# Three blocks of recurrence decays ahead of the first softmax exponentials, and a memory value block ahead of the first transposes

## The chip, the cores and the metric

The kernel runs on one core of one Trainium2 chip. The metric is the device time of one launch in microseconds (us), over several executions; the kernel before has a median of 713.94 us of three (712.97 to 714.98). One further execution was recorded by the hardware profiler, and every row below is from that one.

Engine names: PE is TensorE, ACT is ScalarE, DVE is VectorE, POOL is GpSimd, SP is SyncE, which here only starts transfers.

## The reference

One encoder layer on 512 tokens of width 1024, all in float32. The part that matters is the token mixer and what stands beside it:

```python
proj = x @ w_in                                   # q | k | v | lru_x | lru_gate
...
scores = jnp.einsum('bcqkgd,bcjkd->bkgcqj', qc, kb) * (HEAD_DIM ** -0.5)
m = jnp.maximum(jnp.max(scores, axis=-1, keepdims=True), sink_l)
p = jnp.exp(scores - m)
probs = p / (jnp.sum(p, axis=-1, keepdims=True) + jnp.exp(sink_l - m))
out = jnp.einsum('bkgcqj,bcjkd->bcqkgd', probs, vb)
...
log_a = -LRU_C * r * jax.nn.softplus(-lru_lambda)
a = jnp.exp(log_a)
mult = jnp.sqrt(jnp.maximum(-jnp.expm1(2.0 * log_a), 0.0))
_, h = lax.associative_scan(combine, (a, mult * (i * xc)), axis=1)
y_lru = jax.nn.gelu(gate) * h
...
k = (mem @ wk).reshape(B, M, MEM_HEADS, MEM_HEAD_DIM)
v = (mem @ wv).reshape(B, M, MEM_HEADS, MEM_HEAD_DIM)
```

Before the mixer there is a layer norm; after it come the output projection with residual and layer norm, a cross attention on 256 memory tokens (which uses `k` and `v` above), and a mixture of 16 experts with two experts for each token. The memory's `v = mem @ wv` depends on nothing in the layer, so the kernel computes it inside the attention, as work that fills TensorE.

## The kernel before, in words

The kernel is written by hand in one block per engine: each engine runs its own list of instructions in the order of the code, and engines meet only at semaphores. Tokens are in 4 tiles of 128 (t = 0 to 3), the recurrence's 512 features in 4 blocks of 128 (ft = 0 to 3), the weights in pieces that SP loads into a staging buffer of two halves. ACT writes the high part of a piece (`split_hi`, L698) into a ring of three pieces, and DVE the low part (`split_lo`, L1108). A float32 product is three TensorE matmuls (L1670 to L1672).

PSUM has 8 banks. `psum_groups` (L123) numbers every group of matmuls; group g goes into bank g mod 8 and waits until group g - 8 has been read. The order of TensorE's attention steps is the table `ATTENTION` (L115), which both `psum_groups` and TensorE's block walk through: `mv q` is a quarter of the memory values (48 matmuls of 256 columns, in two groups), `S t` the scores of a token tile (L1754), `PT t` the transposes of its probabilities (L1680), `O t` its output (L1772), `out t` the first part of its output projection.

In this stage each engine does the following.

- PE: mv 0, S 0, S 1, PT 0, mv 1, mv 2, S 2, O 0, PT 1, mv 3, O 1, S 3, PT 2, O 2 and so on.
- ACT: `mem_values(0)` (L854, reads mv 0 out of PSUM), `soft_exp(0)` (L814 and L818: eight exponentials and one more), `split_hi` of the last memory piece (L698), `decays(0)` to `decays(3)` (L801 a tanh, L803 an exponential), `soft_exp(1)`, `mem_values(1)`, `prob_T(0)` (L825, reads PT 0), four square roots of the recurrence's gains (L867), `split_hi` of the first output piece, `mem_values(2)`, `att_split(0)` (L833), `prob_T(1)`, `soft_exp(2)`.
- DVE: `soft_max(0)` (L1244 to L1249: mask, maxima), `soft_norm(0)` (L1254 to L1256), `soft_max(1)`, `split_lo` of the last memory piece, `lru(0)` to `lru(3)` (L1277 to L1279, from the decays to what is under the square root), `soft_norm(1)`, `split_lo` of the first output piece, `att_out(0)` (L1263, reads O 0), `lru_scan(0)` (L1284 to L1286), `soft_max(2)`, and then on in the same manner to `att_out(3)` and `att_lo_t(3)` (L1270).

`soft_exp(t)` waits for `soft_max(t)`, `soft_norm(t)` for `soft_exp(t)`, PT t for `soft_norm(t)`, `prob_T(t)` for PT t, O t for `prob_T(t)`, and `att_out(t)` for O t. `lru(ft)` waits for `decays(ft)`, the square root ft for `lru(ft)`. `decays(ft)` itself waits only for the gates, which are done before `mem_values(0)`. The pieces of the memory values 1 and 2 are split before the scores begin. ACT's functions come in tables: where the next function is in another table, a table load (ACT_TABLE_LOAD) stands ahead of it.

Of the kernel before, what the change touches and what calls it, by code (L numbers as in the profile page):

```python
# [28 lines left out]
FT = D_LRU // P  # L29
# [56 lines left out]
def constants():  # L86
# [25 lines left out]

ATTENTION = [("mv", 0), ("S", 0), ("S", 1), ("PT", 0), ("mv", 1), ("mv", 2), ("S", 2), ("O", 0), ("PT", 1),  # L115
             ("mv", 3), ("O", 1), ("S", 3), ("PT", 2), ("O", 2), ("out", 0), ("PT", 3), ("out", 1), ("O", 3),
             ("out", 2), ("sq1", 0), ("out", 3), ("sq0", 0), ("sq", 0)]

# [4 lines left out]
def psum_groups():  # L123
# [6 lines left out]
    g += [("rope", n) for n in range(5)] + [("vwin", 0), ("vwin", 1)]  # L130
    for name, t in ATTENTION:
        g += {"sq1": [("sqF", 1)], "sq0": [("sqF", 0)], "sq": [], "out": [("out", 0, t, 0)], "O": [("O", t)]}.get(
# [50 lines left out]
def encoder_layer(nc, A, consts, rots, y_out):  # L183
# [4 lines left out]
    for n, (name, _, _) in enumerate(pieces):  # L188
        first_piece.setdefault(name, n)
# [16 lines left out]
    with ctx:  # L206
        def sb(name, shape, dt=F32):
            return ctx.enter_context(nc.sbuf_tensor(name, shape, dt))
# [31 lines left out]
        mv = sb("mv", [P, NT, 2])  # L240
# [180 lines left out]
        def bank(g):  # L421
            return psum[:, G[g] % 8, :]

        def wait_full(eng, g):

            eng.wait_ge(psum_full[G[g] % 8], G[g] // 8 + 1)
# [9 lines left out]
        def free(ins, g):  # L436

            ins.then_inc(psum_read[G[g] % 8], 1)
# [47 lines left out]
        def _(eng):  # L486
# [6 lines left out]
            def load_piece(w):  # L493
                _, parts, width = pieces[w]
                if w in EARLY:
                    if w in EARLY_AFTER:
                        eng.wait_ge(w_lo, 2 * EARLY_AFTER[w] + 2)
                    n = 2048 // len(parts)
                    for h, part in enumerate(parts):
                        eng.dma_start(scr[:, EARLY[w], h * n:(h + 1) * n].rearrange("p (k n) -> p k n", n=width),  # L500
                                      part.rearrange("(k p) n -> p k n", p=P)).then_inc(early_in[w], 16)
                    return
                for h in range(2):
                    nth = STAGED.index(w)
                    if nth > 0:

                        eng.wait_ge(w_lo, 2 * STAGED[nth - 1] + h + 1)
                    eng.dma_start(stage[:, h, :].rearrange("p (k n) -> p k n", n=width),
                                  parts[h].rearrange("(k p) n -> p k n", p=P)).then_inc(stage_in[h], 16)
# [180 lines left out]
        def _(eng):  # L690
            def split_hi(w):

                for h in range(2):
                    wait_landed(eng, w, h)
                    if w >= RING:

                        wait_full(eng, last_use(w - RING))
                    eng.activation(wring[:, w % RING, 0, h * 1024:(h + 1) * 1024], landed(w, h),  # L698
                                   ACT.Copy).then_inc(w_hi, 1)
# [100 lines left out]
            def decays(ft):  # L800
                eng.activation(th[:, ft, :], ra[:, ft, :], ACT.Tanh, scale=sp[:, 6, ft:ft + 1]).then_inc(decay, 1)  # L801
                eng.wait_ge(decay, 2 * ft + 1)
                eng.activation(ra[:, ft, :], ra[:, ft, :], ACT.Exp, scale=sp[:, 7, ft:ft + 1]).then_inc(decay, 1)  # L803

            def soft_exp(t):

                b = t % 2
                eng.wait_ge(row_max, t + 1)
                if t >= 2:
                    for k in range(2):  # L810
                        wait_full(eng, ("PT", t - 2, k))
                for h in range(HEADS):
                    par, hp = h % 2, h // 2
                    i = eng.activation(prob[:, b, h, :], bank(("S", t, par))[:, hp * P:(hp + 1) * P], ACT.Exp,  # L814
                                       bias=nmx[:, b, h:h + 1], scale=HD ** -0.5, accum_out=psm[:, b, h:h + 1])
                    if hp == 3:
                        free(i, ("S", t, par))
                eng.activation(esk[:, b, :], esk[:, b, :], ACT.Exp).then_inc(exp_done, 1)  # L818
# [31 lines left out]
            def mem_values(q):  # L850

                for m in range(MT):
                    wait_full(eng, ("mv", q, m))
                    i = eng.activation(mvv[:, m, q * 256:(q + 1) * 256], bank(("mv", q, m))[:, 0:256], ACT.Copy)  # L854
                    free(i, ("mv", q, m))

            mem_values(0)
            soft_exp(0)
            split_hi(mv0 + RING)
            for ft in range(FT):  # L860
                decays(ft)
            soft_exp(1)
            mem_values(1)
            prob_T(0)
# [802 lines left out]
        def _(eng):  # L1667
# [158 lines left out]

            for name, t in ATTENTION:
                if (name, t) == ("S", 0):
# [258 lines left out]
```

## Time and profile before

| what | value |
| --- | --- |
| median of three executions | 713.94 us (712.97 to 714.98) |
| the profiled execution, its own time | 711.89 us |
| its span, first to last instruction | 710.1 us |
| outside the span | 1.79 us |
| busy share: PE, DVE, ACT, POOL | 85%, 56%, 42%, 10% |
| mean granted TensorE clock | 0.940 of full speed |

A busy share is a mean over the whole launch. The stage that the change touches is a short one, from about 138 us (the last reads of mv 0) to about 197 us (the first part of the output projection) of the span. A row of a timeline shows the start, the duration, the engine, the line, the operation and, in brackets, how long the engine was idle before it and which instruction ended that. Neighbours on an engine overlap a little, so that a start may lie 0.1 us before the row above it ends.

### The profile page before, as it was taken

What the parts mean: (1) busy time and instruction counts of PE and PEld (TensorE: products, weight loads), DVE (VectorE), ACT (ScalarE), POOL (GpSimd) and SP (SyncE); (2) the same over time, 40 slices, a digit from 0 to 9 for tenths busy, and PEclk for the clock granted to TensorE, in tenths of its full rate; (3) what the DMA queues carried; (4) which work ended last, traced back from release to release, by engine and by line L of the source; (5) the groups of instructions that cost most, each with busy time, mean ns of one, the idle gap of its engine ahead of it and who ended that gap; (6) DMA issues with size and microseconds to landing.
All of it is one profiled execution on the core that took longest, in us unless ns stands there. A gap on an engine that the chain in (4) does not pass through costs nothing.

```text
span 710.1 us, 16033 instructions
## 1 busy us (share of the span) xinstructions
PE 607.0 (85%) x6044; PEld 444.5 (63%) x6044; DVE 394.9 (56%) x649; ACT 298.2 (42%) x559; POOL 69.6 (10%) x63
## 2 busy tenths in 40 slices
PE   3999999969899899999994299999999999878800
PEld 3998887668668788856783156656565655545500
DVE  3988222777965942450485734562646465645348
ACT  5963224487642534450112042542626265443221
POOL 1002500300000610000000510000000000000050
PEclk8999999989899999999998599999999999999965
DMA  9954832311252074174319529799998999999154
GB/s 296 361 126 138 273 124 63 63 60 61 70 158 70 0 264 152 60 250 164 119 71 389 222 73 377 265 413 413 410 413 305 412 411 412 411 412 408 32 193 174
DMA packets 72678, 161.25 MB, mean 227 GB/s; under 512 B 16704, under 2 KB 36288, under 8 KB 72640
## 3 DMA queue, kind: packets, MB, share of 16 engines
q1 hardware_dynamic: 66368, 139.78, 53.7%
q0 software_dynamic: 3776, 13.64, 5.5%
q10 hardware_dynamic: 2496, 7.34, 2.8%
q8 instruction: 22, 0.36, 0.2%
q14 instruction: 16, 0.13, 0.1%
HBM read 147.11 MB, written 13.63 MB: 226 GB/s over the span
## 4 chain that ended last, share of the span: by engine, by line
PE 57%; DMA 16%; DVE 12%; issue 6%; ACT 4%; SPq 1%; DVEq 1%; ACTq 1%; POOL 1%; POOLq 0%
PE psum L1998 11%; DMA land<-in_w_up_e 10%; PE psum L1670 10%; PE psum L1672 10%; PE psum L1671 10%; PE psum L2021 5%; PE psum L1895 2%; PE psum L1879 2%; DVE wring L1108 2%; PE psum L2007 2%; PE psum L1680 2%; DMA land<-in_w_gate_e 1%; DMA x_rows<-xres 1%; DVE xres L1141 1%; DMA scr<-in_wk_mem 1%
## 5 line engine op out<-in xcount | busy, mean ns | idle before, releaser
L1998 PE MATMUL psum<-scr,kvm 128*32 128x256 f32 x2560 | 151.5, 388 | 9.9 <-DVE kvm L1602 8.9
L1998 PEld LDWEIGHTS psum<-scr,kvm 128*32 128x32 f32 x2560 | 81.3, 111 | 63.1 <-issue 14.9
L1108 DVE TENSOR_TENSOR wring<-stage,wring 128x1024 fp32r<-128x1024 f32 x42 | 52.3, 1275 | 94.6 <-ACT wring L698 94.3
L1583 DVE COPY scr<-land 128x2048 f32 x60 | 72.0, 1219 | 27.7 <-PE psum L1998 15.2
L2021 PE MATMUL psum<-scr,qs 128*32 128x256 f32 x1280 | 76.9, 380 | 3.6 <-issue 1.6
L1670 PE MATMUL psum<-actT,wring 128*128 128x512 f32 (+1 forms) x192 | 71.9, 375 | 3.5 <-DVE actT L1152 3.5
L1671 PE MATMUL psum<-actT,wring 128*128 128x512 f32 (+1 forms) x192 | 71.3, 371 | 0.0
L1672 PE MATMUL psum<-actT,wring 128*128 128x512 f32 (+1 forms) x192 | 71.3, 371 | 0.0
L1019 ACT ACTIVATE scr<-land 128x2048 f32 x30 | 57.2, 1908 | 18.9 <-PE psum L1998 9.6
L698 ACT ACTIVATE wring<-stage 128x1024 fp32r<-128x1024 f32 x42 | 42.9, 1060 | 48.1 <-PE psum L1672 33.3
L2021 PEld LDWEIGHTS psum<-scr,qs 128*32 128x32 f32 x1280 | 41.4, 110 | 31.2 <-issue 5.8
L1588 DVE TENSOR_TENSOR kvm<-kvm,psum 64x256 f32<-64x256 f32 x40 | 16.9, 423 | 70.5 <-ACT kvm L1024 70.1
L1670 PE MATMUL psum<-wring,actT 128*128 128x512 f32 x128 | 52.4, 410 | 2.7 <-DVE actT L1379 1.7
L1602 DVE COPY kvm<-psum 32x256 f32<-32x256 f32 x80 | 33.8, 422 | 31.9 <-PE psum L2021 31.0
L1672 PE MATMUL psum<-wring,actT 128*128 128x512 f32 x128 | 51.2, 400 | 0.0
L1671 PE MATMUL psum<-wring,actT 128*128 128x512 f32 x128 | 51.2, 400 | 0.0
L1032 ACT ACTIVATE kvm<-psum 32x256 f32<-32x256 f32 x80 | 29.9, 373 | 39.2 <-PE psum L2021 38.5
L644 POOL TENSOR_SCALAR xres<-xres 128x1024 f32<-128x1024 f32 x12 | 35.0, 2945 | 103.2 <-PE psum L1680 103.1
L1670 PEld LDWEIGHTS psum<-actT,wring 128*128 128x128 f32 x192 | 36.1, 188 | 10.0 <-issue 3.9
L1672 PEld LDWEIGHTS psum<-actT,wring 128*128 128x128 f32 x192 | 36.1, 188 | 6.3
L1671 PEld LDWEIGHTS psum<-actT,wring 128*128 128x128 f32 x192 | 36.2, 188 | 6.2
L1024 ACT ACTIVATE kvm<-psum 64x256 f32<-64x256 f32 x40 | 14.8, 371 | 51.4 <-PE psum L1998 51.4
(262 smaller groups left out, 939.2 us busy)
## 6 DMA issues: line engine op xcount, KB each, us to landing
land<-in_w_gate_e SPq DMA_DIRECT2D x60, 512.0 KB, 11.4
land<-in_w_up_e SPq DMA_DIRECT2D x60, 512.0 KB, 12.6
land<-in_w_down_e SPq DMA_DIRECT2D x30, 1024.0 KB, 14.2
stage<-in_w_in SPq DMA_DIRECT2D x10, 512.0 KB, 5.5
moe_rows<-kvm ACTq DMA_DIRECT2D x40, 128.0 KB, 4.9
scr<-in_wk_mem SPq DMA_DIRECT2D x4, 1024.0 KB, 12.0
moe_rows<-qs POOLq DMA_DIRECT2D x8, 512.0 KB, 6.2
stage<-in_wv_mem SPq DMA_DIRECT2D x8, 512.0 KB, 4.3
```

The lines of the kernel that those rows point to most:

```text
L644: eng.tensor_scalar(xres[:, t, :], xres[:, t, :], ALPHA, None, ALU.mult).then_inc(scaled, 1)
L698: eng.activation(wring[:, w % RING, 0, h * 1024:(h + 1) * 1024], landed(w, h), ACT.Copy).then_inc(w_hi, 1)
L1019: eng.activation(scr[:, i, :], land[:, bass.ds(((e + 1) & 1) * 6 + i, 1), :] .rearrange("p a n -> p (a n)"), ACT.Copy).then_inc(w_copied[i ...
L1032: i = eng.activation(moe_o[b * GW:(b + 1) * GW, j * CB:(j + 1) * CB], psum[j * GW:(j + 1) * GW, 4 + b, 0:CB], ACT.Copy)
L1108: eng.tensor_tensor(wring[:, w % RING, 1, s], landed(w, h), wring[:, w % RING, 0, s].bitcast(F32), ALU.subtract).then_inc(w_lo, 1)
L1583: eng.tensor_copy(scr[:, i, :], land[:, bass.ds(((e + 1) & 1) * 6 + i, 1), :] .rearrange("p a n -> p (a n)")).then_inc(w_copied[i], 1)
L1602: i = eng.tensor_copy(moe_o[b * GW:(b + 1) * GW, j * CB:(j + 1) * CB], psum[j * GW:(j + 1) * GW, 4 + b, 0:CB])
L1670: eng.matmul(out, s[0], m[0], start=first, stop=False)
L1671: eng.matmul(out, s[0], m[1], start=False, stop=False)
L1672: return eng.matmul(out, s[1], m[0], start=False, stop=last)
L1998: i = eng.matmul(psum[j * GW:(j + 1) * GW, 2 + g % 2, 0:CB], xgT[:, k, gx * GW:(gx + 1) * GW], scr[:, k // 2, s:s + CB], start=k == 0, sto ...
L2021: i = eng.matmul(psum[j * GW:(j + 1) * GW, 4 + b, 0:CB], hT[:, at:at + GW], scr[:, 4 + f // 2, s:s + CB], start=f == 0, stop=f == FFT - 1)
```

## The change

The table `ATTENTION` has mv 1 ahead of PT 0, and ACT does `decays(0)` to `decays(2)` ahead of `soft_exp(0)` and keeps only `decays(3)` where all four were:

```diff
-ATTENTION = [("mv", 0), ("S", 0), ("S", 1), ("PT", 0), ("mv", 1), ("mv", 2), ("S", 2), ("O", 0), ("PT", 1),
+ATTENTION = [("mv", 0), ("S", 0), ("S", 1), ("mv", 1), ("PT", 0), ("mv", 2), ("S", 2), ("O", 0), ("PT", 1),
...
             mem_values(0)
+            for ft in range(FT - 1):
+                decays(ft)
             soft_exp(0)
             split_hi(mv0 + RING)
-            for ft in range(FT):
-                decays(ft)
+            decays(FT - 1)
             soft_exp(1)
             mem_values(1)
             prob_T(0)
```

One line more in the file moves every later line number by 1. In PSUM, mv 1 and PT 0 exchange their two banks each, and nothing else moves.

ScalarE's order at the place where the two token tiles' exponentials (L814), the split (L698) and the decays (L801, L803) stand:

```order
 L792 ACTIVATE att<-psum 128x512 x2
 L854 ACTIVATE kvm<-psum 128x256 x2
-L814 ACT_TABLE_LOAD
-L814 ACTIVATE att,psm<-psum,nmx 128x128 x8
-L818 ACTIVATE esk<-esk 128x8
-L698 ACTIVATE wring<-stage 128x1024 x2
 L801 ACTIVATE scr<-scr,sp 128x512
-L803 ACTIVATE scr<-scr,sp 128x512
-L801 ACTIVATE scr<-scr,sp 128x512
+L803 ACT_TABLE_LOAD
 L803 ACTIVATE scr<-scr,sp 128x512
 L801 ACTIVATE scr<-scr,sp 128x512
```

The first tanh (L801) now runs on the table that the sigmoids before it left, and the one table load has moved from ahead of the exponentials of tile 0 to between the first tanh and the first decay's exponential; there are as many loads as before.

TensorE's order behind the scores of tiles 0 and 1 (the row of 32), before the change, the transposes being the row of 8:

```order
L1754 MATMUL psum<-scr,qs 64x128 x32
L1680 MATMUL psum<-cst,att 128x128 x8
L1670 MATMUL psum<-wring,memT 128x256
L1671 MATMUL psum<-wring,memT 128x256
L1672 MATMUL psum<-wring,memT 128x256
```

The same place with the change, up to the second product of mv 1:

```order
L1755 MATMUL psum<-scr,qs 64x128 x32
L1671 MATMUL psum<-wring,memT 128x256
L1672 MATMUL psum<-wring,memT 128x256
L1673 MATMUL psum<-wring,memT 128x256
L1671 MATMUL psum<-wring,memT 128x256
```

The 48 matmuls of mv 1 now stand between the scores and the 8 transposes, and mv 2 follows the transposes. The orders of DVE, POOL and SP are the same as before.

## Rows read from the trace of the kernel before

**Rows 1.** The page, the chain that ended last, shares by engine.

```profile
PE 57%; DMA 16%; DVE 12%; issue 6%; ACT 4%; SPq 1%; DVEq 1%; ACTq 1%; POOL 1%; POOLq 0%
```

**Rows 2.** The chain in order of time, 148 to 166 us (start us, us, what).

```profile
148.18 1.97 PE psum L1680 x8
150.15 0.21 PE psum L1670
...
153.48 0.12 PE psum L1671
...
162.94 0.12 PE psum L1672
...
164.58 1.05 PE psum L1772 x16
165.65 0.69 DVE qs L1263
```

**Rows 3.** Timeline of PE, scores of tiles 0 and 1 and transposes of tile 0.

```profile
138.96 2.59 PE L1754 MATMUL psum<-scr,qs 64*64 64x128 f32 x64 [1.26 <-DVE qs L1225]
148.18 1.97 PE L1680 MATMUL psum<-cst,att 128*128 128x128 f32 x8 [6.63 <-DVE att L1256]
```

**Rows 4.** Timeline of ACT, 137 to 164 us.

```profile
137.73 0.38 ACT L854 ACTIVATE kvm<-psum 128x256 f32<-128x256 f32 x1 [2.41 <-PE psum L1672]
138.13 1.28 ACT L814 ACT_TABLE_LOAD   x1
143.42 0.37 ACT L814 ACTIVATE att<-psum,nmx 128x128 f32<-128x128 f32 x1 [4.00 <-DVE esk L1249]
...
148.17 0.76 ACT L801 ACTIVATE scr<-scr,sp 128x512 f32<-128x512 f32 x1
...
152.32 0.70 ACT L801 ACTIVATE scr<-scr,sp 128x512 f32<-128x512 f32 x1
...
158.72 1.28 ACT L867 ACT_TABLE_LOAD   x1
160.02 2.19 ACT L867 ACTIVATE scr<-scr 128x512 f32<-128x512 f32 x4
162.11 1.99 ACT L698 ACTIVATE wring<-stage 128x1024 fp32r<-128x1024 f32 x2
```

**Rows 5.** Timeline of DVE, 146 to 166 us.

```profile
146.46 0.17 DVE L1254 TENSOR_TENSOR rden<-psm,esk 128x8 f32<-128x8 f32 x1 [3.08 <-ACT esk L818]
...
158.79 0.43 DVE L1279 TENSOR_SCALAR scr<-scr 128x512 f32<-128x512 f32 x1
...
159.57 1.23 DVE L1256 TENSOR_TENSOR att<-att,rden 128x1024 f32<-128x1024 f32 x1
163.19 2.36 DVE L1108 TENSOR_TENSOR wring<-stage,wring 128x1024 fp32r<-128x1024 f32 x2 [2.39 <-ACT wring L698]
```

**Rows 6.** Stretches of 2 us: busy time (and count) of PE, PEld, DVE, ACT, POOL, granted clock, DMA share, GB/s.

```profile
146.00:148.00 2.00, 0.00 (x0) 0.00 (x0) 1.47 (x3) 2.00 (x5) 0.00 (x0) 0.60 0.00 0
...
152.00:154.00 2.00, 2.00 (x14) 2.00 (x13) 1.93 (x5) 1.97 (x5) 0.00 (x0) 0.69 0.77 259
...
184.00:186.00 2.00, 1.48 (x6) 1.08 (x7) 2.00 (x3) 1.01 (x2) 0.00 (x0) 0.50 0.01 4
...
190.00:192.00 2.00, 2.00 (x17) 1.44 (x17) 1.10 (x2) 1.56 (x2) 0.00 (x0) 0.80 0.51 173
```

**Rows 7.** Timeline of PE, 173 to 197 us.

```profile
173.33 1.59 PE L1754 MATMUL psum<-scr,qs 64*64 64x128 f32 x32
...
184.40 2.35 PE L1680 MATMUL psum<-cst,att 128*128 128x128 f32 x8 [3.08 <-DVE att L1256]
...
195.35 1.06 PE L1800 MATMUL psum<-scr,cst 128*32 128x512 f32 x8
```

**Rows 8.** Timeline of DVE, 175 to 197 us.

```profile
175.25 1.28 DVE L1245 TENSOR_REDUCE mx<-psum 128x4 f32<-128x512 f32 x2
...
195.81 0.69 DVE L1270 TENSOR_TENSOR actT<-qs,actT 128x512 fp32r<-128x512 f32 x1 [0.70 <-ACT actT L833]
```

## The prediction, made before the changed kernel ran

> **What bounds the kernel now.** I first read the chain that ended last on the page [rows 1]: PE holds 57% of it, DVE 12%, ACT 4%. These are shares of the whole launch and say little about one stage, so the next view is the same chain in order of time between 148 and 166 us [rows 2]. There it lies on PE alone: the transposes of tile 0 at 148.18, then 96 matmuls of mv 1 and mv 2, then the scores of tile 2, then O 0 (164.58 + 1.05 = 165.63), and at 165.65 DVE's `att_out(0)` takes over. Then PE's timeline [rows 3]: the scores of tiles 0 and 1 end at 138.96 + 2.59 = 141.55, and PE stands still for 6.63 us until DVE has normalised tile 0. During that idle time the granted clock falls (0.60 of full speed in 146 to 148, 0.69 in 152 to 154 [rows 6]), from the level of 2.4 GHz to that of 1.2 GHz, and the chain shows the price: a matmul of mv 1 every 0.21 us up to about 153.4, every 0.12 us after that [rows 2].
>
> A chain names one path only, so I looked for a second one that ends close to it. DVE's `att_out(0)` also stands behind `split_lo` of the first output piece, at 163.19 + 2.36 = 165.55 [rows 5]. That split waited 2.39 us for ACT's `split_hi` at 162.11, which stands behind four square roots (160.02 + 2.19), a table load (158.72), and before these four blocks of decays (from 148.17) [rows 4]. **So two paths end within 0.1 us of each other at `att_out(0)`, and a change must shorten both.** Last, ACT is idle early: after `mem_values(0)` (137.73 + 0.38) it loads its table at once, and then waits 4.00 us for `soft_max(0)`; its first exponential starts at 143.42 [rows 4]. Behind 165.65 DVE and ACT carry the chain in turns to about 196.5, where the last output projection of the first half starts.
>
> **Part 1, the decays.** Three of the four blocks move to 138.13. A block takes (152.32 - 148.17) / 3 = 1.38 us from start to start [rows 4], three take 4.15 us; the table load of 1.28 us is now between the first tanh and its exponential, and the row shows that after a load the next instruction that has its data starts 0.02 us behind (158.72 + 1.28 to 160.02). 138.13 + 4.15 + 1.30 = 143.58 us, where the exponentials started at 143.42. So tile 0's exponentials come **0.16 us later**, and the whole block is otherwise hidden in the idle time. Ends of this cost: 0 (the first tanh may overlap the read ahead of it by 0.1 us, and the idle time takes the rest), and one more load's length, 1.28 us, if the switch behind a fresh tanh costs more than this row shows. I take 0.16, by the nearest row. The Trainium skill ("ScalarE: Activation LUTs", What ACT_TABLE_LOAD costs) says that a switch costs about 1283 ns for the load and another 1380 ns for a drain, 2.66 us in all; by that the exponentials would be 1.5 us late and the gain below 1.0 us. The trace agrees with the load's length and not with the drain.
>
> What it gives: DVE works without a gap from 146.46 to 159.57 + 1.23 = 160.80 (`soft_norm(0)`, `soft_max(1)`, split, four `lru`, `soft_norm(1)`) [rows 5]; it is 0.16 later now, to 160.96. ACT is free 4.15 us earlier, so the roots of blocks 0 to 2 run while DVE still does `lru`, and only the last root waits: for `lru(3)`, which ends at 158.79 + 0.43 + 0.16 = 159.38. One root takes 2.19 / 4 = 0.55, `split_hi`'s first half 1.99 / 2 = 1.0, so DVE's split starts at about 161.0, where it was 163.19, and ends at 163.3. No DMA is issued by the moved blocks; SP starts the output piece's transfers off the same DVE split as before, now 0.16 later, and ACT asks for them at 160 where it asked at 162.11.
>
> **Part 2, PE.** mv 1's weights are split before the scores begin and its banks are those of the window values, read before mv 0 is; so its 48 matmuls start at 141.55 on a full clock: 48 x 0.12 = 5.8 us, to 147.4. The idle time before the transposes shrinks from 6.63 to about 0.9 us, so I expect no fall of the clock there; 8 transposes take half of 1.97, mv 2 another 5.8, to 155.0; the scores 1.5, to 156.5 (their banks are free when `soft_exp(1)` ends: 143.58, plus 146.46 - 143.42 = 3.0 for a tile, 1.99 for the split, 1.38 for the last decays, 3.0 again: 153.0), O 0 1.05, to 157.6; the reads of mv 1 and `prob_T(0)` that it waits for took 158.72 - 156.7 = 2.0 before, so they are done by 155. PE's end of 165.63 becomes 157.6: 8 us, of which the kernel can use only what the other path leaves. PE then waits for `soft_norm(1)`, to 161.
>
> **The sum.** `att_out(0)` starts at 163.3, where it was 165.65: **2.4 us**. Taken alone, neither part would do it: without part 2 the reads of mv 1 and O 0 keep their old times, without part 1 `split_hi` does.
>
> **Does it last?** Behind `att_out(0)` every step of ACT and DVE waits for one that is 2.4 us earlier. PE must keep up: transposes of tile 1 at 161, mv 3 (48 x 0.12) to 167.9, O 1 to 168.9, then the scores of tile 3, which wait for `soft_exp(2)` to free their banks and started at 173.33 [rows 7], so now by 170.9 at the latest, and take 1.59: done at 172.5, and DVE's `soft_max(3)` asks for them at 175.25 - 2.4 = 172.85 [rows 8]. The rest of the launch, the expert stage's transfers too, is started off this chain and not by a time of its own, so I let the whole 2.4 us stand. Against the profiled execution: 711.89 - 2.4 = 709.5 (span 707.7). That execution is 2.05 us below the median of the runs shown; the same 2.4 off 713.94 gives **711.5 us**.
>
> Bounds of the sum: 1.0 with the dearest switch above. Up to 2.9: in the profiled execution the clock came back about 5.2 us after PE resumed at 148.18, in the next fall (PE resumes at 184.40 [rows 7], the clock is back at 60% of the stretch 190 to 192 [rows 6]) after about 6.4 us; 1.2 us more at half speed would cost the kernel before another 0.5 us, and the change nothing.
>
> **Rivals.**
>
> 1. *The switch drains.* The table load behind the first tanh takes 1.28 us more. For it: no row shows a load between two functions of one block. Against it: the 0.02 us. The gain is 1.1, the time 712.8.
> 2. *PE is late at the end of the stage.* The squares of the recurrence end at 195.35 + 1.06 = 196.41 [rows 7], and the last projection could start at 195.81 + 0.69 = 196.50 [rows 8]: PE has 0.1 us to spare, having run at half speed from 184 to about 190.8 [rows 6]. If it stays slow 2.4 us longer against the now earlier DVE, it does 1.2 us less work: gain 1.2, 712.7.
> 3. *The new idle time of PE slows it, and the kernel gets slower.* PE now idles from 157.6 to 161. It fell in an idle time of 3.08 us before 184.40 [rows 6, 7], so it may fall here. Slow throughout, the transposes take 1.97, mv 3 48 x 0.21 = 10.1, O 1 2.1, the scores 3.2, to 178.4, while DVE needs their second half at 173.5: 4.9 late, 2.5 more than the gain, 716.4. If the clock comes back after 6.4 us, as it did after 184.40, it is back at 167.4, and the scores end at 173.4: just in time. It decides only if it stays slow some 6 us longer than in any fall here.
> 4. *The weights are late.* ACT asks for the first output piece 2.2 us sooner. The transfers show as a DMA share of 0.77 in 152 to 154 [rows 6], well ahead of 160, so I give this nothing of its own.
>
> **How the numbers follow.** A measurement of this kernel tells about 0.3%, 2.1 us, from no change. The forecast gets 0.72; 2.4 us is just over that bound, and what it misses is more likely upward (0.5 us for a longer half speed before), so I put 0.55 of it at faster and 0.17 within. Rival 1 gets 0.08 and rival 2 0.13, both within 0.3%; rival 3 gets 0.07, slower. Together: faster 0.55, within 0.38, slower 0.07. The range takes in the gains from 1.0 to 2.9 (711.0 to 712.9) and the spread of the runs shown, about 1 us, below, half of that above: 710.0 to 713.5.
>
> **What would show it.** Right: the load between L801 and L803 at about 139, the first exponential of tile 0 at 143.5 to 143.6; PE idle under 1.5 us before the transposes, with the clock at full speed from 141 to 157; DVE's split of the output piece near 161.0 and `att_out(0)` near 163.3; the last projection near 194.1; span near 707.7. Wrong: exponentials at 145 (rival 1); `soft_max(3)` waiting for PE (rival 3); PE without idle time before the last projection (rival 2); or `att_out(0)` early and the span unchanged, which would mean that a later stage has a time of its own.

## The result and the profile after

Over 13 executions the changed kernel has a median of 711.49 us (707.42 to 712.80), the kernel before 712.97 us (710.09 to 715.38, also 13). The ratio is 0.9956, with a 95% interval of 0.9937 to 0.9974: faster by 3.1 us at face value, by 1.9 to 4.5 within the interval. The medians alone differ by 1.5 us and the means by 2.5, so executions that scatter over 5 us leave the size open between these. The profiled execution took 707.63 us, with a span of 705.8, at the lower end of its runs, so the 4.3 us between the two spans are not the size of the change. The first scores start at 138.57 in this execution and at 138.96 in the one before; distances below are counted from there.

ScalarE's timeline of the changed kernel, as in [rows 4] (start us, us, engine, line, operation, idle time before it):

```profile
137.38 0.38 ACT L854 ACTIVATE kvm<-psum 128x256 f32<-128x256 f32 x1 [2.41 <-PE psum L1673]
137.66 0.71 ACT L801 ACTIVATE scr<-scr,sp 128x512 f32<-128x512 f32 x1
138.39 1.28 ACT L803 ACT_TABLE_LOAD   x1
139.68 0.72 ACT L803 ACTIVATE scr<-scr,sp 128x512 f32<-128x512 f32 x1
...
143.05 0.36 ACT L814 ACTIVATE att<-psum,nmx 128x128 f32<-128x128 f32 x1
...
153.98 1.28 ACT L868 ACT_TABLE_LOAD   x1
155.28 1.15 ACT L868 ACTIVATE scr<-scr 128x512 f32<-128x512 f32 x2
157.08 0.63 ACT L868 ACTIVATE scr<-scr 128x512 f32<-128x512 f32 x1 [0.65 <-DVE scr L1280]
158.87 0.63 ACT L868 ACTIVATE scr<-scr 128x512 f32<-128x512 f32 x1 [1.16 <-DVE scr L1280]
159.40 2.00 ACT L698 ACTIVATE wring<-stage 128x1024 fp32r<-128x1024 f32 x2
```

The three blocks fit into the old wait: the first exponential starts 143.05 - 138.57 = 4.48 us behind the first scores, where it was 143.42 - 138.96 = 4.46. The load behind the fresh tanh is followed by its exponential after 0.01 us (138.39 + 1.28 to 139.68). The first two roots now run beside DVE's `lru`, and the last two each wait for theirs.

TensorE's timeline, as in [rows 3] and [rows 7]:

```profile
138.57 2.59 PE L1755 MATMUL psum<-scr,qs 64*64 64x128 f32 x64 [1.24 <-DVE qs L1226]
...
147.79 1.09 PE L1681 MATMUL psum<-cst,att 128*128 128x128 f32 x8 [0.69 <-DVE att L1257]
...
160.47 1.09 PE L1681 MATMUL psum<-cst,att 128*128 128x128 f32 x8 [3.28 <-DVE att L1257]
...
170.34 1.59 PE L1755 MATMUL psum<-scr,qs 64*64 64x128 f32 x32 [2.00 <-ACT att L814]
172.48 1.97 PE L1681 MATMUL psum<-cst,att 128*128 128x128 f32 x8 [0.55 <-DVE att L1257]
...
188.96 0.50 PE L1671 MATMUL psum<-wring,actT 128*128 128x512 f32 x1 [1.78 <-DVE actT L1271]
```

The idle time ahead of tile 0's transposes is 0.69 us instead of 6.63, and they take 1.09 us instead of 1.97, at the full 2.4 GHz. PE now waits 3.28 us ahead of tile 1's transposes, as worked out, and the tile 2 ones are at half speed (1.97).

The chain in order of time, as in [rows 2], with DVE's split and `att_out(0)` (L1264) and, at its end, PE in the projection of tile 2:

```profile
158.41 0.44 DVE scr L1280
158.98 0.43 issue
159.40 1.05 ACT wring L698
160.48 2.36 DVE wring L1109 x2
162.84 0.60 DVE qs L1264
...
189.76 0.43 PE psum L1673
190.19 0.43 PE psum L1671
```

PE is gone from the first half of the stage: `lru(3)`, the last root (158.87 on ScalarE's timeline; its time stands as `issue` in the chain), the split and `att_out(0)` stand directly behind each other. `att_out(0)` on DVE's timeline, which starts an instruction a little before the one ahead ends:

```profile
162.75 0.69 DVE L1264 TENSOR_TENSOR qs<-psum,feat 128x512 f32<-128x512 f32 x1
```

Call **A** the distance from the first score to `att_out(0)`: 165.65 - 138.96 = 26.69 before [rows 2], 162.75 - 138.57 = 24.18 now. **The stage up to there is 2.51 us shorter.** At its end a matmul of 512 columns takes 0.43 us: PE is at half speed again, and on the chain.

The granted clock in stretches of 4 us, before and after (columns as in [rows 6]), before first:

```profile
184.00:188.00 4.00, 3.48 (x12) 2.79 (x13) 3.97 (x6) 2.38 (x5) 0.00 (x0) 0.50 0.21 41
188.00:192.00 4.00, 4.00 (x22) 2.96 (x22) 3.06 (x4) 1.98 (x3) 0.00 (x0) 0.65 0.63 223
...
204.00:208.00 4.00, 4.00 (x12) 3.13 (x11) 3.85 (x5) 1.87 (x2) 0.00 (x0) 0.57 0.00 0
```

The same stretches after the change:

```profile
184.00:188.00 4.00, 3.17 (x26) 2.28 (x24) 3.44 (x5) 1.52 (x4) 0.00 (x0) 1.00 0.76 254
188.00:192.00 4.00, 3.04 (x8) 2.44 (x9) 3.22 (x4) 3.52 (x6) 0.00 (x0) 0.68 0.14 24
...
204.00:208.00 4.00, 4.00 (x19) 3.33 (x18) 3.93 (x5) 0.00 (x0) 0.00 (x0) 1.00 0.11 23
```

Before, the output projection behind 204 us ran at half speed (12 matmuls in 4 us); in this execution after the change it did not (19). Whether the change does that, or chance, no pair of profiles can say. That became the main question of the experiments: **is the change worth the 2.5 us of its stage, or more?**

### The profile page after: what moved, and what is told of

It reads as the page before. It is cut to its first block, busy times and chain, and to the rows that moved or that the text cites. A ratio compares the mean times of both kernels' runs of the same rounds, so it can differ in the third digit from the quotient of the medians.

```text
span 705.8 us, 16033 instructions
## 1 busy us (share of the span) xinstructions
PE 603.8 (86%) x6044; PEld 441.5 (63%) x6044; DVE 394.8 (56%) x649; ACT 298.0 (42%) x559; POOL 68.5 (10%) x63
## 4 chain that ended last, share of the span: by engine, by line
PE 57%; DMA 16%; DVE 13%; issue 6%; ACT 5%; SPq 1%; DVEq 1%; ACTq 1%; POOL 0%; POOLq 0%
PE psum L1999 11%; DMA land<-in_w_up_e 10%; PE psum L1671 10%; PE psum L1673 10%; PE psum L1672 10%; PE psum L2022 5%; DVE wring L1109 2%; PE psum L1896 2%; PE psum L1880 2%; PE psum L2008 2%; DMA land<-in_w_gate_e 2%; DMA x_rows<-xres 1%; PE psum L1681 1%; DVE xres L1142 1%; DMA scr<-in_wk_mem 1%
## 5 line engine op out<-in xcount | busy, mean ns | idle before, releaser
L698 ACT ACTIVATE wring<-stage 128x1024 fp32r<-128x1024 f32 x42 | 42.8, 1060 | 46.4 <-PE psum L1673 31.8
```

## The experiments

Besides A, each profile was read at DVE's first instruction on the sums of squares (**S**, distance from the first score) and at the first read of the experts' transposed tokens (`xgT`, L1577 before), which splits what lies behind S. The experts' column ends at DVE's first read of the experts' outputs (L1657 before), the tail at the end of the span. All distances are in us.

| run | A | S | S to experts | experts | tail | time: ratio (95%) |
| --- | --- | --- | --- | --- | --- | --- |
| before | 26.69 | 64.36 | 201.71 | 279.75 | 25.32 | |
| the change, first profile | 24.18 | 62.69 | 199.87 | 279.00 | 25.67 | 0.9956 (0.9937 to 0.9974) |
| e1, PE's order alone | 26.01 | 63.64 | 201.48 | 282.72 | 25.86 | 0.9995 (0.9981 to 1.0009) |
| e2, decays alone | 26.65 | 64.24 | 201.58 | 280.03 | 25.67 | 1.0005 (0.9988 to 1.0022) |
| e3, the change again | 24.18 | 62.20 | 201.27 | 279.82 | 25.77 | 0.9963 (0.9943 to 0.9984) |
| e4, before with fillers | 26.00 | 63.58 | 201.60 | 280.30 | 25.43 | 0.9987 (0.9969 to 1.0005) |
| e5, four blocks ahead | 25.53 | 63.11 | 203.04 | 282.23 | 25.33 | 0.9978 (0.9963 to 0.9993) |
| e6, `lru(0)` up | 22.39 | 60.07 | 201.60 | 279.47 | 25.49 | 0.9921 (0.9904 to 0.9938) |
| e7, and `lru_scan(1)` up | 22.40 | 58.59 | 201.33 | 282.41 | 25.47 | 0.9931 (0.9914 to 0.9949) |
| e8, and late fillers | 22.39 | 57.43 | 201.52 | 280.26 | 25.78 | 0.9884 (0.9868 to 0.9900) |
| e9, the change, late fillers | 24.18 | 61.75 | 199.82 | 280.83 | 25.52 | 0.9955 (0.9936 to 0.9974) |
| e10, before, late fillers | 26.63 | 64.22 | 199.81 | 282.29 | 26.33 | 0.9983 (0.9967 to 1.0000) |

### e1 and e2: each half alone

```diff
-... ("S", 1), ("PT", 0), ("mv", 1), ("mv", 2) ...
+... ("S", 1), ("mv", 1), ("PT", 0), ("mv", 2) ...
```

> mv 1 ahead of the transposes alone, decays where they were. Measure A is the time from the first score matmul to att_out(0) on DVE: 26.69 us before (165.65 - 138.96), 24.18 with the change (162.75 - 138.57). Theory (two paths must shorten together): ACT only loses its 0.4 us wait for mv 1, its four roots still run in one row behind the decays, so split_hi starts about 0.4 to 0.6 us sooner and A is 26.1 to 26.3; the time falls by 0.4 to 0.6 us, under 0.1%. Rival (PE's idle time and half speed alone were the price): A is near 24.2 and the time falls by about 2.5 us, 0.35%.

```diff
             mem_values(0)
+            for ft in range(3):
+                decays(ft)
             soft_exp(0)
             split_hi(mv0 + RING)
-            for ft in range(FT):
+            for ft in range(3, FT):
                 decays(ft)
```

> Three blocks of decays ahead of the exponentials alone, PE's order as before. Theory: PE's path is untouched (transposes after the idle time at half speed, mv 1, mv 2, scores, O 0), so A stays 26.6 to 26.8 and DVE waits 1 to 2 us for O 0 behind its split; the time is unchanged within 0.1%. Rival (ACT's order alone was the price): A near 24.2, 2.5 us less.

A is 26.01 with PE's order alone and 26.65 with the decays alone: 0.68 and 0.04 us, together 0.72, of the 2.51 that the two give at once. Neither time differs from before. ScalarE's timeline of e1, from the table load of the roots to the split:

```profile
157.77 1.28 ACT L867 ACT_TABLE_LOAD   x1
159.06 2.19 ACT L867 ACTIVATE scr<-scr 128x512 f32<-128x512 f32 x4
161.16 1.99 ACT L698 ACTIVATE wring<-stage 128x1024 fp32r<-128x1024 f32 x2
```

DVE's timeline of e2, from `soft_norm(1)` to `att_out(0)`:

```profile
159.59 1.23 DVE L1258 TENSOR_TENSOR att<-att,rden 128x1024 f32<-128x1024 f32 x1
163.16 2.36 DVE L1110 TENSOR_TENSOR wring<-stage,wring 128x1024 fp32r<-128x1024 f32 x2 [2.35 <-ACT wring L698]
165.63 0.69 DVE L1265 TENSOR_TENSOR qs<-psum,feat 128x512 f32<-128x512 f32 x1
```

In e1 the four roots run in one row ahead of the split, as before. In e2 DVE again waits 2.35 us for ACT's split, which is surprising at first, since ACT has 4.1 us less to do. ACT's timeline of e2 shows why:

```profile
154.44 0.38 ACT L854 ACTIVATE kvm<-psum 128x256 f32<-128x256 f32 x1 [1.58 <-PE psum L1674]
157.32 0.38 ACT L854 ACTIVATE kvm<-psum 128x256 f32<-128x256 f32 x1 [2.49 <-PE psum L1674]
157.60 1.08 ACT L825 ACTIVATE att<-psum 128x512 f32<-128x512 f32 x2
```

ACT reads mv 1 (L854) ahead of the roots in its order and waits 1.58 and 2.49 us for the late mv 1: what the decays gave is given back to a read. I had expected DVE to wait for O 0 here; the wait is on ACT, and A is the same. PE's path has not moved either: O 0 runs from 164.49 to 165.58 in e2, and `att_out(0)` starts at 165.63. So both halves are needed, and this holds for ACT's path alone too: the roots' place depends on mv 1.

### e3: the change again

> The change as it is, a second profile. Theory (2.4 to 2.5 us in this stage, the rest of the difference between the two first profiles is TensorE's clock behind it): A is 24.1 to 24.3 again; the time from the first score matmul to the end of the span, 567.2 us in the first profile and 571.1 before, is not tied to A and comes out anywhere in 567 to 571.5, by how long TensorE is at half speed behind 200 us. Rival (the change itself gains 1.5 to 2 us more behind its stage): that time is again within 0.5 us of 567.2, with no half speed between 202 and 210 us. Time against before: 0.996 to 0.997.

A is 24.18 to the hundredth again. Behind it the second profile differs from the first: from the first score to the end of the span 569.06 us, not 567.23. The clock by the same view:

```profile
200.00:204.00 4.00, 4.00 (x18) 3.38 (x19) 2.38 (x5) 2.61 (x4) 0.00 (x0) 0.66 0.10 37
204.00:208.00 4.00, 4.00 (x18) 3.24 (x17) 3.36 (x4) 0.00 (x0) 0.00 (x0) 0.92 0.12 25
```

The half speed in the output projection is there with the change too (0.66 in 200 to 204). That part of the first pair's 4.3 us was chance. The ratio, 0.9963 of 713.64, is 2.6 us.

### e4, e9 and e10: fillers against the clock

A filler is a matmul into a bank that the next group overwrites. This is the edit of e4. The 50 matmuls of 256 columns ahead of tile 0's transposes are in e4 only; the rest is the whole edit of e10 (on the kernel before) and of e9 (on the change):

```diff
+            def filler(g, n, c=None):
+                wait_free(eng, g)
+                for _ in range(n):
...
+                        eng.matmul(bank(g), ones, cst[:, C_TRI:C_TRI + 512], start=True, stop=True)
...
             def prob_T(t):
+                if t == 0:
+                    filler(("PT", 0, 0), 50)
+                if t == 3:
+                    filler(("PT", 3, 0), 3, 1)
                 eng.wait_ge(prob_done, t + 1)
...
+                filler(("out", 0, 1, 1), 1, 1)
                 wait_read(eng, ("sqF", 0))
```

> The kernel before, with filler matmuls on TensorE into banks that are overwritten anyway: 50 of 256 columns while it waits for the transposes of tile 0, 3 of 512 columns ahead of those of tile 3, 1 ahead of the sums of squares. Theory: the clock stays at full speed through the stage; PE's path to O 0 shortens by about 2.3 us, but ACT's does not, so A is only 0.4 to 0.6 us less, 26.1 to 26.3; the half speed at 204.5 to 207.7 is gone, worth 1.4 us there. In all about 2 us less than the profiled execution of before. Rival (the clock alone was the price in the stage): A near 24.4.

> The change with the same late fillers on TensorE as the run before (3 matmuls of 512 columns ahead of the transposes of tile 3, 1 ahead of the sums of squares), beside the kernel before with the same fillers. Question: the runs of the change were 2.7 to 3.1 us faster than before in the ratio, the stage shows 2.5. Theory (the rest is scatter of the clock behind the stage, which the change does not steer): A 24.2, the sums of squares at 62.1 to 62.3 us from the first score, no half speed between 184 and 215; the median is 2.2 to 2.8 us under that of the kernel before with the same fillers. Rival (the change also shortens the half speed behind its stage): with the fillers in both, the difference falls to 2 us or less.

> The kernel before with the late fillers alone. Theory: A 26.7 and PE at half speed from 146 to 153 as in the kernel before, no half speed between 184 and 215; 0.5 to 1.4 us under the kernel before. Rival (half speed there is harmless): the same time as before.

In e4 the clock stayed at full speed in the whole stage, and A is 26.00: the clock alone is not the price, it buys 0.69 us, as much as PE's order in e1. O 0 is done 24.37 us behind the first score there (161.97 + 1.09 - 138.69), and `att_out(0)` still starts at 26.00, behind ACT's roots and split. In e9 and e10 the clock is at full speed from 184 to 232 in both, and then S differs by 64.22 - 61.75 = 2.47 us and A by 2.45. Their medians, 709.25 and 712.07, differ by 2.8, the upper end of what was expected, and their means by 2.2, its lower end. The expectation for e4's total was about 2 us less than before and came out as 0.9 (0.9987, an interval that includes none). Two things took from it. Outside the span, e4's executions spend 2.1 us on average, where those of the kernel before spend 1.8. And in its profile half speed came at another place, in 320 to 328, where the kernel before had none.

```profile
320.00:324.00 4.00, 2.70 (x9) 2.22 (x10) 0.69 (x1) 0.06 (x1) 0.00 (x0) 0.82 1.00 380
324.00:328.00 4.00, 4.00 (x15) 3.15 (x14) 0.00 (x0) 0.00 (x0) 0.00 (x0) 0.76 0.18 69
```

e10 was expected 0.5 to 1.4 us under before; the ratio gives 1.2 with an interval from none to 2.4, so it is not told from no change.

### e5 and e6: what sets A

Both edits are against the changed kernel.

```diff
             mem_values(0)
-            for ft in range(FT - 1):
+            for ft in range(4):
                 decays(ft)
             soft_exp(0)
             split_hi(mv0 + RING)
-            decays(FT - 1)
```

> The change with all four blocks of decays ahead of the exponentials of tile 0, so that one block no longer fits into ACT's wait. A was 24.18 us in both profiles of the change, 26.69 before. Theory (DVE's gapless row behind the exponentials sets A): the exponentials come one block, 1.37 us, later and A is 25.5 to 25.6; about 1.4 us slower than the change. Rival (ACT's roots set A, DVE has room): A stays 24.2.

```diff
             soft_max(0)
+            lru(0)
             soft_norm(0)
             soft_max(1)
             split_lo(mv0 + RING)
-            for ft in range(FT):
+            for ft in range(1, FT):
                 lru(ft)
```

> The change, with DVE's lru(0) moved into its 3.06 us wait for the exponentials of tile 0, ahead of soft_norm(0). Theory (DVE's row from soft_norm(0) to soft_norm(1) sets A, the last root waits for lru(3)): the row is one lru shorter, 1.79 us; A is 22.3 to 22.5, about 1.8 us less than the change. Rival (ACT is next in line with its table load and roots, or O 0 is late): A 23.5 or more.

The fourth block makes A 25.53, one block (1.35 us) more. DVE's timeline of e5, its wait for the exponentials of tile 0:

```profile
147.15 0.17 DVE L1254 TENSOR_TENSOR rden<-psm,esk 128x8 f32<-128x8 f32 x1 [4.42 <-ACT esk L818]
```

DVE's timeline of e6, the same wait with `lru(0)` in it:

```profile
142.52 0.68 DVE L1278 TENSOR_TENSOR scr<-scr 128x512 f32<-128x512 f32 x1
143.23 0.69 DVE L1279 SCALAR_TENSOR_TENSOR scr<-scr 128x512 f32<-128x512 f32 x1
143.96 0.43 DVE L1280 TENSOR_SCALAR scr<-scr 128x512 f32<-128x512 f32 x1
145.67 0.17 DVE L1255 TENSOR_TENSOR rden<-psm,esk 128x8 f32<-128x8 f32 x1 [1.28 <-ACT esk L818]
```

With 1.79 us of DVE's work moved into the wait, A falls by 1.79, to 22.39. So behind the change it is DVE's gapless row that sets A, and each microsecond on it counts in full. Only because the first decays are done by then can `lru(0)` stand there at all.

### e7 and e8: a version that beats both

This edit stands on top of e6; e8 adds the late fillers.

```diff
             att_lo_t(0)
+            lru_scan(1)
             soft_norm(2)
             soft_max(3)
             att_out(1)
-            lru_scan(1)
             lru_scan(2)
```

> As the run before, and DVE's lru_scan(1) moved into its 2.46 us wait for the exponentials of tile 2, ahead of soft_norm(2). Theory (behind att_out(0) DVE and ACT carry the chain in turns): A as in the run before; att_out(2) is 1.8 to 1.9 us earlier again against A, until soft_norm(3) meets soft_exp(3); together 3.5 to 3.7 us under the change, a ratio to before of 0.990 to 0.992. Rival (PE sets the end of the stage): att_out(2) gains, the sums of squares do not.

> As the run before, with filler matmuls on TensorE: 3 of 512 columns while it waits for the transposes of tile 3, 1 ahead of the sums of squares, into banks that are overwritten anyway. Theory (the half speed behind 200 us costs about 1.4 us where it falls): no stretch below full speed between 184 and 215 us, 0.5 to 1.4 us less than the run before. Rival (the fall is harmless, or the fillers delay the sums): the same or up to 0.5 us more.

`lru_scan(1)` fills DVE's wait for tile 2's exponentials. `att_out(2)` comes 1.76 us earlier than in e6 (44.81 behind the first score, 46.57 there), where 1.8 to 1.9 was expected. PE is at half speed in 168 to 172 (0.58), the scores of tile 3 take 2.42 us instead of 1.59, and DVE now waits for the exponentials behind them:

```profile
175.88 0.17 DVE L1255 TENSOR_TENSOR rden<-psm,esk 128x8 f32<-128x8 f32 x1 [0.81 <-ACT esk L818]
```

In e6 the same scores were slow too (2.66 us), but `lru_scan(1)` stood in that place and DVE did not wait. At S the gain is 1.48 (58.59): the 16 matmuls that form the sums of squares took 2.21 us, the last of them at half speed, where they took 1.95 in e6. The time, a ratio of 0.9931 where 0.990 to 0.992 was expected, is not under that of e6 (0.9921), with intervals that overlap widely: the profile shows 282.41 us in the experts, 2.9 more than in e6.

With the late fillers (e8) no stretch between 136 and 232 is under full speed, S is 57.43, and the ratio **0.9884 (0.9868 to 0.9900), 705.16 us: faster than both kernels**. That is 3.3 us under e7, more than the 0.5 to 1.4 expected, and not all of it belongs to the fillers: `att_out(2)` is at 43.91 in this profile, 0.90 earlier than in e7, before the first filler runs (176.14), as the scores of tile 3 happened to run at full speed.

## Why the prediction was right or wrong

**Two paths that end within 0.1 us: shown.** e1 and e2 take one half each and leave A at 26.01 and 26.65; e4 takes PE's delay away without either half, and ACT's path still holds A at 26.00. What I had wrong is where e2 waits, at ACT's read of mv 1 rather than at O 0.

**The cost of the decays, 0.16 us: mis-sized, it is 0.02.** The tanh overlaps the read ahead of it (137.66, in a read that starts at 137.38). A switch with a drain did not occur: 0.01 us behind the load. The Trainium skill ("ScalarE: Activation LUTs", What ACT_TABLE_LOAD costs) puts another 1380 ns of drain on a switch; the measurement decides against it here, where a load stands between two dependent functions.

**PE's new order: as worked out.** mv 1 at full speed, 0.69 us of idle time (about 0.9 expected), O 0 done at 156.09 + 1.09, which is 18.6 us behind the first score, as worked out and long before it is needed. "Only the last root waits" missed: the third waits too (0.65 us), at no cost.

**The sum, 2.4 us at `att_out(0)`: 2.51**, the same in both profiles of the change.

**"Every step behind is 2.4 us earlier": this step missed in part.** At S the gain is 1.67 in the first profile and 2.16 in the second; with the late fillers in both kernels it is 2.47. The rows around the last output projection show where it went, before the change first:

```profile
192.19 1.06 ACT L698 ACTIVATE wring<-stage 128x1024 fp32r<-128x1024 f32 x1 [0.17 <-DMA stage<-in_w_out]
196.56 0.50 PE L1670 MATMUL psum<-wring,actT 128*128 128x512 f32 x1
```

The same place after the change:

```profile
189.60 1.06 ACT L698 ACTIVATE wring<-stage 128x1024 fp32r<-128x1024 f32 x1 [0.48 <-DMA stage<-in_w_out]
193.22 0.69 DVE L1271 TENSOR_TENSOR actT<-qs,actT 128x512 fp32r<-128x512 f32 x1 [0.70 <-ACT actT L833]
194.48 0.50 PE L1671 MATMUL psum<-wring,actT 128*128 128x512 f32 x1
```

`att_out(2)` still has the whole gain, 2.50 us. Then ACT waits 0.48 us for the transfer of half an output piece, where it waited 0.17, and 2.20 us are left at DVE's last instruction ahead of the projection (195.81 - 138.96 against 193.22 - 138.57). Rival 4 gave late weights nothing; here they cost 0.3 us, at a later piece than the one it looked at. In the second profile the wait is 0.51 us and accounts for all that is missing at S; e9 has no such wait, so that the change itself brings it is not shown. In the first profile PE, at half speed from 189, follows with the projection at 194.48 without idle time ahead of it, 0.57 us behind DVE's end (193.22 + 0.69), and 1.69 us are left. That is the sign named for rival 2; with the transfer the loss is 0.84 us, where rival 2 alone was priced at 1.2. In the second profile PE waits 1.02 us there, and rival 2 is absent.

Half speed in 172 to 180 cost nothing at S: e9 has it too (0.56 and 0.59) and keeps the whole gain. The fall that rival 3 feared, in PE's wait ahead of tile 1, is absent in the first profile (160 to 164 at 1.00) and present in e3 (0.57), and in neither was `soft_max(3)` late.

**The time: the step that failed is "the same 2.4 off 713.94".** A median of three executions was the wrong thing to subtract from: with 13 the kernel before is at 712.97 (and at 712.57 to 713.64 in the three later measurements, of 17 to 35), so that 711.5 stood for only 1.5 us, while the ratio says 3.1 (1.9 to 4.5), and 2.6 in the second measurement. That the median of the changed kernel came out at 711.49, on the forecast, is luck: the base was taken 0.97 us too high, and the medians of this measurement differ by 1.5 us where the stage gains 2.5.

I also took the spread between executions for noise of about 1 us at each end; it is 5 us wide for either kernel. Behind S the profiles differ by up to 6 us (S to the end, 504.5 to 510.6) and not in the order of the edits: 199.8 to 203.0 up to the experts, and 279.0 to 282.7 in the experts. The first of these follows the number of stretches of half speed that fall there, apart from one that all twelve profiles have in the last 25 us: none gives 199.8 to 199.9 (three profiles), one 201.3 to 201.7 (eight), two 203.0 (e5). The late fillers do not settle that number: the stretch at about 200 us, which seven of the eight profiles without them have, is absent in all four with them, but two of these have one elsewhere (e4 in 320 to 328, e8 in 240 to 248). e9 and e10, both without that half speed up to the experts (199.82 and 199.81), differ by 2.5 at S. So 2.5 us is what the stage shows; that the ratio's 3.1 is more than that is not shown, and its interval holds both. The scatter inside the experts' stage was measured, not explained; it stays open.

## What to carry to other kernels

Where a chain passes through one engine, look for the second path that ends at the same join, and price both: here either half alone gave 0.04 to 0.7 us, the two 2.5. A wait on an in-order engine can be filled with work whose inputs are ready, up to the wait's length; the fourth block cost its full length. And where executions scatter more than the edit is worth, read distances between two instructions of the stage, close behind the edit: A repeated to 0.01 us in three profiles of the change, S, 38 us further on, to 0.9 us, and the times spread over 5.

## What the runs showed of the hardware

The same wait of TensorE may or may not be followed by half speed: ahead of tile 1's transposes the clock stayed at 1.00 in one profile of the change and was at 0.57 of full speed in 160 to 164 in the other, with the same instructions. The Trainium skill ("TensorE: Matmul & The Clock Gate", Part 1) says that the count of slow matmuls varies from run to run of one kernel, and these two profiles agree. A launch without a fall at one place may have it at another: e4 and e8 had none from 136 to 232, and had one in 320 to 328 and in 240 to 248.

One such stretch between S and the experts went with 1.4 to 1.9 us (201.3 to 201.7 against 199.8 to 199.9), a second with about 1.5 more (203.0).
